# Attention's filler groups dealt anew, and retention's group norm signalled per bank and placed behind the fourth filler

### What is the reference?

```python
h = rmsnorm(x, norm_g)
rq, rk, rv, rg, aq, ak, av, ag, mr, ma = split(h @ w_in)
ret = group_norm(bidirectional_retention(rq, rk * 128**-0.5, rv))     # 4 heads, 256 wide, chunks of 128
y_r = (silu(rg) * ret) @ w_ret_o
aq, ak = rmsnorm(aq, q_norm_g), rmsnorm(ak, k_norm_g)                 # per head of 64
att = window_attention(aq, ak, av, sink)                              # 16 query, 4 key heads, 3 key blocks
y_a = (silu(ag) * att) @ w_attn_o
out = x + (sigmoid(mr) * y_r + sigmoid(ma) * y_a) @ w_out
```

### Which lines change?

Retention: the group norm increments `a_tn` after each two heads, output matmuls wait for their own bank's two heads, other waits count two a step, and the norm stands behind the fourth filler where a step has more than four. Attention: query projection 0 moves into the stage before, its squares go to `att`, query projection 3 and the second `tq` move from the prologue into the steps, the fillers are dealt to other steps, the first 12 left-over merge gates and 4 attention gates are spread four to a chunk over the first four chunks, and the engines' query normalisations move to fit. The load of `w_ao` is issued at step 18 and not at 12.

```diff
--- before.py
+++ after.py
@@ -793,9 +793,9 @@
             e.wait_ge(v_q, 2 * (n // 2) + 2)
             if n == 0:
                 e.wait_ge(a_bpb, NOWN)
-            if n >= 1:
-                e.wait_ge(a_tn, n)
             for h in range(4):
+                if n >= 1 and h % 2 == 0:
+                    e.wait_ge(a_tn, 2 * n - 1 + h // 2)
                 bank = banks[PS_O[h // 2]][:, 256 * (h % 2):256 * (h % 2 + 1)]
                 vsl = slice(256 * h, 256 * (h + 1))
                 e.matmul(bank, lhsT=ATb[n % 2][:, h, :], rhs=v_tok[:, n, vsl], start=True, stop=False)
...
@@ -920,7 +920,8 @@
                 o = e.activation(out=tn[:, 256 * h:256 * (h + 1)],
                                  in_=banks[PS_O[h // 2]][:, 256 * (h % 2):256 * (h % 2 + 1)],
                                  func=AF.Identity, scale=rs[:, h:h + 1], bias=nmr[:, h:h + 1])
-            o.then_inc(a_tn, 1)
+                if h % 2:
+                    o.then_inc(a_tn, 1)
 
         fwd_state(0)
         for g in RPRO:
@@ -934,12 +935,15 @@
                     act_ret_filler(e, g)
             if i + 2 < NOWN:
                 fwd_state(i + 2)
-            for g in FB[i]:
+            for j, g in enumerate(FB[i]):
+                if j == 4:
+                    group_norm(i)
                 if g[0] == "ro":
                     act_ret_out(e, g[1], banks[r_bank(g)])
                 else:
                     act_ret_filler(e, g)
-            group_norm(i)
+            if len(FB[i]) <= 4:
+                group_norm(i)
 
     def dve_ret_filler(e, g):
         kind, i = g
...
@@ -1121,6 +1125,11 @@
     tmp = [A(191, 1024, BF16), A(206, 1024, BF16)]
     ssa, msa, rsa = A(46.75, 64, F32), A(46.8125, 64, F32), A(46.875, 64, F32)
     rec = A(46.9375, 32, F32, "p (r g) -> p r g", r=2)
+
+    def squares_of(i):
+
+        return att[:, 0:512] if i == 0 else qn[:, 512 * (i % 2):512 * (i % 2 + 1)]
+
     PS_S, PS_PV, PS_G = [[0, 1], [2, 3]], [4, 5], [6, 7]
     t_s, a_s, v_p, t_pv, v_rec, v_att = (sem("t_s"), sem("a_s"), sem("v_p"), sem("t_pv"), sem("v_rec"),
                                          sem("v_att"))
@@ -1142,21 +1151,22 @@
         for n in range(NOWN):
             b, t = n // 4, n % 4
             s = 6 * n
-            if n:
-                F[s + 1].append(("ta", n - 1))
-                if n + 1 < NOWN:
-                    F[s + 1].append(("tq", n + 1))
-            if n + 2 < NOWN:
-                F[s + 1].append(("q", 2 * (n + 2)))
-                F[s + 4].append(("q", 2 * (n + 2) + 1))
             if b:
                 groups = branch_order(b - 1) + [("ag", 8 * b + j) for j in range(8)]
                 mine = groups[6 * t:6 * (t + 1)]
+                places = [0, 1, 3, 4, 4, 5] if t == 0 else [0, 1, 2, 3, 4, 5]
             else:
-                mine = [("mr", 20 + 6 * t + j) for j in range(6)] if t < 2 else [("ag", 2 * t + j) for j in range(2)]
-            places = [0, 0, 3, 3, 4, 5] if t == 0 else [0, 3] if b == 0 and t >= 2 else [0, 0, 2, 3, 3, 5]
+                mine = ([("mr", 20 + j) for j in range(12)] + [("ag", 4 + j) for j in range(4)])[4 * t:4 * (t + 1)]
+                places = [0, 2, 4, 5]
+            if n + 1 < NOWN:
+                F[s].append(("q", 2 * n + 3))
+                F[s + 3].append(("tq", n + 1))
+            if n:
+                F[s + 1].append(("ta", n - 1))
             for g, k in zip(mine, places):
                 F[s + k].append(g)
+            if n + 2 < NOWN:
+                F[s + 3].append(("q", 2 * n + 4))
         return F
 
     KSTEPS = 18 + KLAG
@@ -1168,11 +1178,12 @@
         seq = [("mr", 0), ("mr", 1)] + [("ro", 24 + j) for j in range(8)] + [("mr", j) for j in range(2, 20)]
         for j, g in enumerate(seq):
             F[3 + j * (KSTEPS - 3) // len(seq)].append(g)
+        F[18].append(("q", 0))
         return F
 
     KFILL = kv_fillers()
     FILL = fillers()
-    PRO = [("q", 0), ("ag", 0), ("q", 1), ("ag", 1), ("q", 2), ("tq", 0), ("ag", 2), ("q", 3), ("ag", 3), ("tq", 1)]
+    PRO = [("ag", 0), ("q", 1), ("ag", 1), ("ag", 2), ("q", 2), ("tq", 0), ("ag", 3)]
     EPI = [("ta", NOWN - 1)] + branch_order(3)
     order = [g for s in range(KSTEPS) for g in KFILL[s]] + PRO + [g for s in range(NS) for g in FILL[s]] + EPI
     place = {g: u for u, g in enumerate(order)}
@@ -1227,6 +1238,22 @@
         e.wait_ge(a_mr, i + 1)
         e.wait_ge(a_ro, i + 1)
         e.scalar_tensor_tensor(out=y, in0=tmA[i % 2], scalar=1.0, in1=y, op0=ALU.add, op1=ALU.mult).then_inc(v_mr, 1)
+
+    def pe_query(e, i, bank):
+        if i == 0:
+            e.wait_ge(d_waq, 16)
+        for k in range(8):
+            o = e.matmul(bank, lhsT=hT_tile(i // 2)[:, k, :], rhs=w_aq[:, k, 512 * (i % 2):512 * (i % 2 + 1)],
+                         start=(k == 0), stop=(k == 7))
+        o.then_inc(t_qp, 1)
+
+    def act_query(e, i, bank):
+        e.wait_ge(t_qp, i + 1)
+        if i == 0:
+            e.wait_ge(v_ssk, 18)
+        else:
+            e.wait_ge(v_qn, i)
+        e.activation(out=qraw, in_=bank, func=AF.Copy).then_inc(a_qr, 1)
 
     def pe_attkv(e):
         e.wait_ge(d_wakv, 16)
...
@@ -1263,6 +1290,8 @@
                 filler_free(e, g)
                 if g[0] == "ro":
                     pe_ret_out(e, g[1], banks[g_bank(g)])
+                elif g[0] == "q":
+                    pe_query(e, g[1], banks[g_bank(g)])
                 else:
                     pe_merge_gate(e, g[1], banks[g_bank(g)])
 
@@ -1284,6 +1313,8 @@
             for g in KFILL[s]:
                 if g[0] == "ro":
                     act_ret_out(e, g[1], banks[g_bank(g)])
+                elif g[0] == "q":
+                    act_query(e, g[1], banks[g_bank(g)])
                 else:
                     act_merge_gate(e, g[1], banks[g_bank(g)])
             hq = s - 4
...
@@ -1540,8 +1560,7 @@
         def mean_square(i):
 
             e.wait_ge(p_sq, i + 1)
-            e.tensor_reduce(out=ssa[:, 0:8], in_=qn[:, 512 * (i % 2):512 * (i % 2 + 1)].rearrange(
-                "p (h d) -> p h d", h=8), op=ALU.add, axis=AX.X).then_inc(v_ssa, 1)
+            e.tensor_reduce(out=ssa[:, 0:8], in_=squares_of(i).rearrange("p (h d) -> p h d", h=8), op=ALU.add, axis=AX.X).then_inc(v_ssa, 1)
             e.wait_ge(v_ssa, i + 1)
             if i:
                 e.wait_ge(p_rsa, i)
@@ -1551,6 +1570,8 @@
         def norm_queries(i):
             c = i % 2
             e.wait_ge(p_rsa, i + 1)
+            if i == 0:
+                e.wait_ge(t_kt, 18)
             e.tensor_tensor(out=qn[:, 512 * c:512 * (c + 1)].rearrange("p (g r d) -> p r g d", g=4, r=2),
                             in0=qraw.rearrange("p (r g d) -> p r g d", r=2, g=4),
                             in1=rsa[:, 0:8].rearrange("p (r g) -> p r g", r=2).unsqueeze(3)
@@ -1559,10 +1580,7 @@
         def filler(g):
             kind, i = g
             bank = banks[g_bank(g)]
-            if kind == "q" and i < 4:
-                mean_square(i)
-                norm_queries(i)
-            elif kind == "ta" and i % 4 == 3:
+            if kind == "ta" and i % 4 == 3:
                 b = i // 4
                 e.wait_ge(a_ta, i + 1)
                 e.wait_ge(v_ag, 8 * b + 8)
@@ -1587,37 +1605,42 @@
                 e.scalar_tensor_tensor(out=tmp[i % 2], in0=tmA[i % 2], scalar=1.0, in1=bank, op0=ALU.add,
                                        op1=ALU.mult).then_inc(v_ao, 1)
 
-        for g in PRO:
-            filler(g)
+        mean_square(0)
+        filler(("ag", 0))
+        norm_queries(0)
+        mean_square(1)
+        filler(("ag", 1))
+        norm_queries(1)
+        filler(("ag", 2))
+        mean_square(2)
+        filler(("ag", 3))
         table(0)
+        norm_queries(2)
         for s in range(NS):
+            k, i = s % 6, 2 * (s // 6) + 3
             if s + 1 < NS:
                 table(s + 1)
+            if k == 1 and i < 2 * NOWN:
+                mean_square(i)
+            elif k == 2 and i < 2 * NOWN:
+                norm_queries(i)
             for g in FILL[s]:
                 filler(g)
-            k, i = s % 6, 2 * (s // 6 + 2)
-            if k == 2 and i < 2 * NOWN:
-                mean_square(i)
-            elif k == 5 and i < 2 * NOWN:
+            if k == 4 and i + 1 < 2 * NOWN:
                 mean_square(i + 1)
+            elif k == 5 and i + 1 < 2 * NOWN:
+                norm_queries(i + 1)
             if s % 3 == 2:
                 normalise(s // 3)
-            if k == 3 and i < 2 * NOWN:
-                norm_queries(i)
-            elif k == 0 and 0 < s and i - 2 < 2 * NOWN:
-                norm_queries(i - 1)
         for g in EPI:
             filler(g)
 
     def pool_att(e):
         def square(i):
-            c = i % 2
             e.wait_ge(a_qr, i + 1)
             if i >= 2:
                 e.wait_ge(t_qt, i // 2)
-            elif i == 0:
-                e.wait_ge(t_kt, 18)
```

(26 more changed lines are left out.)

### Where does the old version spend its time?

The page is one execution under the profiler, slowest core; times in us unless marked ns, Lnnn a source line. Parts: engine busy times, 40 slices in busy tenths (PEclk is TensorE's granted clock), DMA queues, the critical chain, the costliest instruction groups (busy, mean ns, idle before and its releaser), DMA issues.

```text
span 1282.6 us, 22420 instructions; the slowest of 8 cores (1277.1 to 1282.6 us)
## 1 busy us (share of the span) xinstructions
PE 1168.0 (91%) x7072; PEld 592.1 (46%) x7196; DVE 724.2 (56%) x1512; ACT 608.2 (47%) x932; POOL 301.6 (24%) x331
## 2 busy tenths in 40 slices
PE   1999999999999989988889899987889899989998
PEld 0554444444444444446555544433434444444443
DVE  4455555555555756656746634544566575566333
ACT  4754444444444257645555554434654555555200
POOL 3211111111100013221313214222235344243110
PEclk9999999999999989999999999998999999999999
DMA  9996776677775118214000096400120000003167
GB/s 162 144 155 94 105 115 99 100 107 105 110 115 100 49 51 164 66 23 61 2 1 1 3 140 101 66 1 1 24 43 2 1 2 1 1 1 67 66 207 252
DMA packets 83650, 93.37 MB, mean 73 GB/s; under 512 B 49872, under 2 KB 53200, under 8 KB 83536
## 3 DMA queue, kind: packets, MB, share of 16 engines
q0 software_dynamic: 29008, 52.50, 27.5%
q1 hardware_dynamic: 54528, 39.43, 12.5%
HBM read 124.48 MB, written 8.39 MB: 104 GB/s over the span
## 4 chain that ended last, share of the span: by engine, by line
PE 79%; issue 6%; ACT 6%; DVE 5%; POOL 2%; DMA 2%; DVEq 0%; ACTq 0%; POOLq 0%
PE ps_all L447 15%; PE ps_all L430 14%; PE ps_all L623 5%; PE ps_all L1213 4%; PE ps_all L1694 4%; PE ps_all L1404 4%; PE ps_all L1430 4%; PE ps_all L1439 4%; PE ps_all L875 4%; PE ps_all L861 3%; PE ps_all L1421 3%; PE ps_all L419 2%; PE ps_all L1249 2%; PE ps_all L853 2%; ACT arena L920 2%
## 5 line engine op out<-in xcount | busy, mean ns | idle before, releaser
L447 PE MATMUL ps_all<-arena 128*128 128x512 bf16 x872 | 211.2, 381 | 7.6 <-ACT arena L306 6.4
L430 PE MATMUL ps_all<-arena 128*128 128x512 bf16 x873 | 208.2, 379 | 1.2
L372 DVE TENSOR_TENSOR arena<-ps_all,arena 128x512 bf16<-128x512 f32 x112 | 77.5, 692 | 171.3 <-PE ps_all L447 169.5
L306 ACT ACTIVATE arena<-ps_all 128x1024 bf16<-128x1024 bf16 x68 | 69.6, 1024 | 199.7 <-PE ps_all L419 198.9
L447 PEld LDWEIGHTS ps_all<-arena 128*128 128x128 bf16 x896 | 87.6, 98 | 111.2 <-issue 8.3
L267 POOL DMA_DIRECT2D arena<-x x112 | 59.8, 536 | 315.5 <-PE ps_all L430 230.8
L430 PEld LDWEIGHTS ps_all<-arena 128*128 128x128 bf16 x896 | 85.1, 98 | 91.3 <-issue 0.3
L285 ACT ACTIVATE arena<-arena 128x1024 bf16<-128x1024 bf16 x112 | 117.9, 1053 | 9.6 <-DMA arena<-x 5.7
L1462 ACT ACTIVATE arena<-ps_all 128x1024 bf16<-128x1024 f32 x96 | 97.7, 1022 | 28.4 <-PE ps_all L1375 28.3
L623 PE MATMUL ps_all<-arena 128*128 128x512 bf16 x374 | 89.3, 388 | 3.6 <-ACT arena L479 3.1
L384 DVE SCALAR_TENSOR_TENSOR arena<-ps_all,arena 128x512 f32<-128x512 f32 x112 | 83.4, 745 | 0.0
(11 more groups left out here) (166 smaller groups left out, 1793.6 us busy)
## 6 DMA issues: line engine op xcount, KB each, us to landing
arena<-x POOLq DMA_DIRECT2D x112, 256.0 KB, 10.0
arena<-x SPq DMA_DIRECT2D x34, 512.0 KB, 5.5
arena<-w_in POOLq DMA_DIRECT2D x4, 2048.0 KB, 16.7
out<-arena SPq DMA_DIRECT2D x16, 512.0 KB, 3.8
arena<-w_in POOLq DMA_DIRECT2D x3, 1024.0 KB, 14.6
arena<-w_in POOLq DMA_DIRECT2D x1, 3072.0 KB, 26.0
arena<-w_in POOLq DMA_DIRECT2D x8, 256.0 KB, 11.4
arena<-w_ret_o POOLq DMA_DIRECT2D x1, 2048.0 KB, 19.7
```

Source lines behind the costliest of these rows:

```text
L430: o = e.matmul(banks[PS_J[u % 3]], lhsT=xr[s % RX][:, 128 * b:128 * (b + 1)], rhs=kp[s % RK], start=(j == 0), stop=(j == 7))
L447: o = e.matmul(banks[PS_K[s % 2]], lhsT=xTs[:, k, :], rhs=w_kg[:, k, :], start=(k == 0), stop=(k == 7))
```

### What were the times without the change?

| what | value |
|---|---|
| time, median of 3 runs | 1284.66 us (1283.43 to 1284.76) |
| the profiled execution | 1284.16 us, span 1282.6 us |
| busy: PE, DVE, ACT, POOL | 91%, 56%, 47%, 24% |
| chain that ended last, by engine | PE 79%, issue 6%, ACT 6%, DVE 5%, POOL 2%, DMA 2% |
| 850 to 900 us: PE busy, granted clock | 39.09 us, 0.90 |
| 900 to 950 us: PE busy, granted clock | 42.60 us, 0.93 |
| 1000 to 1050 us: PE busy, granted clock | 44.74 us, 1.00 |
| 1150 to 1200 us: PE busy, granted clock | 45.45 us, 1.00 |

### What was predicted before the run?

TensorE, busy 91% of the span, bounds the kernel; only its waits, clock and moved work shift the end. Gains of 12 + 8 + 2 + 11 = 33 us take 1284.7 to about 1252 us, range 1237 to 1268 us.

### Did it help?

Change in run time: -1.2%.

The changed kernel took 1268.52 us (median of 4 runs, 1267.84 to 1269.65) against 1284.41 us for the kernel before in the same runs: ratio 0.9878, 95% interval 0.9861 to 0.9895. It is 15.9 us faster, where 33 us were forecast, and the time lies just above the range. All times and ratios are of undisturbed runs, those in which no die ran at a lower clock than the other.

A forecast was written before the change was run, and what follows sets the result against it.

The forecast's parts named there:

- Retention, forecast 12 us: Retention's output matmuls: signalling the norm after two activations covers nearly all their 16.1 us wait; 12 us counted.
- Prologue, forecast 10 us net: Attention's prologue, 10.9 us waits and slow clock: about one of four query normalisations stays exposed; 8 us, plus 2 clock.
- Steps, forecast 11 us: Attention's steps: query transposes' wait for VectorE and query projections' for ScalarE's copy go, some new waits come; 11 us.
- The strongest way to be slower: Early norm stalls ScalarE, mean squares hold both filler banks: about 1 us in 48 places, 1300 us; slower 0.06.

### Why was the prediction right in direction and wrong in size?

The main cause of the measured outcome: the change makes the kernel 15.9 us faster because two sets of waits shrank. Attention's prologue, the stretch before its steps, is 11.9 us shorter (26.0 to 14.1 us), 7.8 us of it waits and slow clock and 4.1 us work that is done elsewhere; retention is 5.9 us shorter. With retention's half of the change alone the kernel took 1279.6 us against 1285.0, with attention's half alone 1276.7 us against 1285.5; the gains add up within the noise. The other half of the forecast gain was eaten by waits for VectorE that the new orders made: in attention's steps the query transposes waited 16.8 us for it where they had waited 6.6, and in retention the state matmuls waited 10.0 us where they had waited 1.3.

- **Retention, forecast 12 us, measured 5.9.** The forecast was that the group norm, signalled after each two heads and taken from the end of ScalarE's list, covers nearly all of the 16.1 us that the output matmuls waited for it. That wait did go (0.6 us). What failed is that nothing was counted for what comes to stand behind the moved norm. ScalarE takes its list in order: the norm, 1.93 us for its four activations, now stands ahead of read-outs that VectorE needs before its state update, and in several steps ScalarE first waits for the norm's own inputs (13.9 us in all, 1.6 before). TensorE's next state matmuls then waited 10.0 us where they had waited 1.3. With the norm last again and only the signal per bank kept, the kernel took 1262.4 us, 6.1 us less, with 6.2 us of wait for the norm and 1.3 us for the state, and retention was 11.3 us shorter than before the change. So the signal per bank alone gives almost the forecast 12 us, and the new place costs about half of it. By the Trainium skill, "PSUM — Partial Sum Buffer", section "Engine vs sequencer instructions", the queues of ScalarE and VectorE are strict first in, first out; the trace agrees: ScalarE's copy of the projected queries began at 618.44 us, at the end of the norm, and at 615.72 us ahead of it where the norm was last.
- **Prologue, forecast 10 us net, measured 7.8.** The step was that of four query normalisations in series about one stays exposed. That held: waits and slow clock there fell from 10.9 to 3.1 us. The moved matmuls (two projections and one set of transposes, 4.1 us) are paid elsewhere, as forecast.
- **Steps, forecast 11 us, measured 1.4 at equal work: this is the step that failed most.** It said that the waits for the query normalisation and for ScalarE's copy go, since the new order sets other groups between them. The copy's 9.1 us did go. The normalisation's wait grew from 6.6 us in the steps to 16.8, and all waits for other engines together fell only from 27.0 to 26.0 us. The forecast looked at neighbours on TensorE and put at nothing the length of the chain from a projection to its transposes: copy, square, reduction, power, multiply, over three engines, of which the power alone takes 1.84 us. Where two groups of eight matmuls lie between the later projection of a chunk and its transposes, as in chunks 0 to 4, 8 and 12, the transposes wait; in the eight chunks with three groups they never do. With the power made a multiply of 0.40 us (so no query norm is computed) the kernel took 1253 us and the steps 14.2 us less, 10.4 us of it waits.
- **A second cause in the same wait.** In chunks 4, 8 and 12 eight gate multiplies of VectorE, 2.78 us, stood inside the chain. Moved behind the normalisation, the kernel took 1262.0 us, 6.5 us less. The waits for the normalisation fell by 3.9 us, the multiplies now hold the output projection behind them for some 2 us, and by estimate some 5 us are slow clock that no longer follows the waits (granted 0.99 over the steps in place of 0.97).
- **Why it is not only the place of the transposes.** With the transposes one group later the normalisation's wait fell from 16.8 to 4.2 us and the kernel still took 1271.6 us, as the projection behind them then waited 11.5 us for its bank.
- **The strongest way to be slower** (ScalarE standing in front of the norm, VectorE's mean squares in front of its fillers holding both filler banks, 1300 us) was seen at the norm: 13.9 us of ScalarE's time in front of the norm in nine waits (1.6 us before), and TensorE's state matmuls waited 8.7 us more. At the filler banks TensorE's waits for VectorE's reading rose only from 4.7 to 7.9 us; that the mean squares are what held them is not shown. The price was far too high: it did not outweigh the gain.

The time missed the range by 0.5 us. All three terms were taken near their full size: each stood on a wait that would vanish, and none on what would end next at the same place. The waits that came in their place, 10.2 us in the steps and 8.7 us in retention, are more than half of the forecast gain.

### What carries over to other kernels?

When work is moved on an engine that takes its list in order, write down what comes to stand behind it, and follow that to the engine that paces the kernel. When a producer and its consumer are dealt to new places, compare the whole chain between them with the time that the places leave, where the fewest groups lie between them and where a block of other work falls into the chain. Where a buffer is guarded by one signal, a finer signal is cheap to try alone: here it made retention 11.3 us shorter, signal and move together 5.9 us.

### What did the runs show of the hardware?

- GpSimd's power on 128x8 values took 1.64 us on average before and 1.84 after, a multiply of the same shape 0.40 us, and a power on 128x4 values (retention's) 1.01 us. So most of the price is the function's, and it grows with the values.
- VectorE's table product (128x1024, bf16, both inputs in SBUF) took 0.69 us, but 1.25 us when it began while GpSimd's product ran. VectorE's and GpSimd's timelines of the changed kernel:

```profile
995.32 0.69 DVE L1539 TENSOR_TENSOR arena<-arena 128x1024 bf16<-128x1024 bf16 x1
...
999.53 1.25 DVE L1539 TENSOR_TENSOR arena<-arena 128x1024 bf16<-128x1024 bf16 x1
```

```profile
999.20 1.04 POOL L1643 TENSOR_TENSOR arena<-arena 128x512 bf16<-128x512 f32 x1 [1.69 <-ACT arena L1256]
```

  GpSimd's ended at 1000.24 us, and 0.54 us later VectorE's was done, close to its usual length. By the Trainium skill, "SBUF — State Buffer", section "SBUF: two separate sides", a VectorE operation with two SBUF inputs and a GpSimd operation that reads SBUF share one pair of ports as an exclusive lock, and whoever starts first holds it for the whole instruction. The trace agrees roughly: VectorE's product lost 0.56 us, where GpSimd's had 0.71 us left.
- TensorE's clock after a short wait was not decided by the wait's length alone. The same wait of 2.87 us stood at the same place on all eight cores of one execution. On the slowest core the granted clock was 0.71 over the ten microseconds behind it: the next eight matmuls took 3.62 us in place of 1.89, and the eight after them 2.66. Five more cores also lost time up to the same place four chunks later, 83.1 to 84.6 us in place of the 81.7 us that the other two cores took. With a wait of 1.80 us there and one of 1.17 us four chunks later all eight cores took 80.9 us, and on the slowest the granted clock stayed 1.00.
